# Grouped-query values computed feature-major with normalized transposed probabilities, and the tile turns moved inside the projection

## The chip, the cores and the metric

The kernel runs on one core of one Trainium2 chip. The metric is the device time of one execution in microseconds (us).

## What is computed

One inference step of a two-layer trunk on 128 context tokens and 512 latent tokens, five tiles of 128 tokens, width 1024, all in float32. What bears on the change:

```python
# per layer
xm   = rmsnorm(h, norm1) * (1.0 + sc1) + sh1
proj = xm @ w_in                                   # qkv, gates, q/k/v of the branches, 4 x 1024 merge gates
# branch d: grouped-query attention, 4 query heads, 2 key/value heads, head width 64
s  = einsum('bqgrd,bkgd->bgrqk', q, k) * scale
p  = softmax(s)
o_d = einsum('bgrqk,bkgv->bqgrv', p, v)            # latent rows read 128 cached keys and 512 latent keys
up = einsum('btnw,nwd->btnd', [o_a, o_b, o_c, o_d], w_branch)
merged = sum_n sigmoid(mgate_n) * up_n
h  = h + g1 * (merged @ w_out)
h  = h + g2 * hier_moe(...)                        # then the next layer
```

Branch b is differential attention (two softmaxes per head, one subtracted from the other), branch a a gated DeltaNet, branch c a spatial-gating mixer.

## The kernel before

The engines are programmed by hand, with counting semaphores; each engine runs its instructions in the order in which the program writes them. A layer is a row of blocks: the input projection, the DeltaNet, the attention, and a block with the merge, the routing and the experts. The experts' block of layer 0 ends with the residual sum, the norm and the input projection of layer 1.

**Input projection** (`project_all`). VectorE multiplies a tile's rows by the reciprocal of their norm (`scale_tile`, L454 and L457); TensorE turns the tile, eight 128x128 transposes (`turn_tile`, L400); ScalarE copies the eight blocks out of PSUM with the modulation's scale and shift (`copy_turned`, L443) and raises `nt_done`. The first chunk of `w_in` makes five items, one for each tile; an item is eight matmuls of 413 columns (L419, `project`). Item i needs the turned and copied tile i. TensorE turns tile i+1 just before it projects item i. ScalarE empties even items (L450) after its last copy of a turned tile, VectorE odd ones (L470). Between the chunks TensorE computes halves of modulation rows from `ada_w` (L268); their weights are loaded by the SP queue into one slot in `load_later_chunks`, behind eight small loads of rows (L254, L257) and the store of `h` (L367). In the block between the layers this runs once `fused` has reached all five tiles, that is, after VectorE has added the experts' output to the last tile (`fuse`, L2220 to L2222). There ScalarE multiplies one gathered row by its weight (`weigh`, L2034), squares for the norm (`std_of`, L436 and L437) and copies turned tiles, in the order that the program writes.

**Attention.** For each of the five tiles eight heads follow, `HEADS = (0, 1, 2, 3, 4, 6, 5, 7)`: 0 to 3 are differential heads, 4 to 7 grouped-query heads, in the pairs (4, 6) and (5, 7), of which the first reads key/value head 0 and the second key/value head 1. A pair's scores are computed together (L1325). Then VectorE takes the maximum (L1495), ScalarE the exponentials with their sum (L1418), VectorE the reciprocal (L1513); for differential heads VectorE combines the two softmaxes (L1507 to L1510). TensorE turns the probabilities in blocks of 128 keys, five for a latent tile (`turn_p`, L1340), ScalarE copies them into `PT` (L1431), and TensorE multiplies them with the values (`values`, L1356), with a block of `PT` stationary and 64 value columns moving. VectorE writes the 128x64 result times the reciprocal sum into `o_all` (`outputs`, L1519). Between these TensorE has a filler, matmuls of the merge gates (L589), four per latent head, whose results ScalarE stores (L607). `turn_p` of a grouped-query head waits for the exponentials alone.

**Merge.** TensorE turns `o_all`, eight blocks a tile (L1804), ScalarE copies them to `oT` (L1968), and 64 parts follow: two matmuls of a branch's up-projection (L1816), ScalarE's sigmoid of the gates read back from DRAM (L1976), VectorE's product (L2062), GpSimd's sum (L2249, L2252). The gates' load is L1702, the branch weights' load L1695, both on the SP queue.

## Time and profile before

| | |
|---|---|
| median of 3 runs | 2430.07 us (2427.24 to 2430.79) |
| the profiled execution, its own time | 2430.09 us |
| its span, first to last instruction | 2428.0 us |
| TensorE busy, share of the span | 2236.0 us, 92% |
| VectorE, ScalarE, GpSimd busy | 36%, 24%, 23% |
| mean granted clock of TensorE | 0.966 of full |

The span is cut nowhere: the profile is one execution from its first instruction to its last, and 2.1 us of its own time lie around the span. A busy share is an average over stages, so what one stage is worth has to be read in that stage, from the order of its instructions and the waits before them. In the trace a float32 matmul stands as two TensorE instructions, a transpose as one; in the order of the program below each stands as one. Times of layer 0 and layer 1 are those of the same code run twice.

### The profile page before, as it was taken

The page shows a single profiled execution, that of the slowest core. Times are in us where ns is not written, and L with a number is a line of the kernel's source. Part 1 is how long each engine was busy: PE and PEld are TensorE (multiplying, and loading weights), DVE is VectorE, ACT ScalarE, POOL GpSimd, SP SyncE. Part 2 cuts the span into 40 slices and gives each one's busy share as a digit, 9 for nine tenths or more (in the row PEclk, how much of TensorE's full clock was granted, in tenths as well). Part 3 has the DMA queues.
Part 4 walks back from the last instruction along what each step waited for, and adds up shares of the span by engine and source line. Part 5 has one row for each costly group of instructions (what it writes and reads, how often), then busy time and mean ns, then how long its engine had stood idle before and what let it go on. Part 6 is the DMA issues. An engine that isn't in the chain of part 4 may idle for free. (4 is left out here: it accounts for less than half of the span.)

```text
span 2428.0 us, 32473 instructions
## 1 busy us (share of the span) xinstructions
PE 2236.0 (92%) x12852; PEld 1362.1 (56%) x12852; DVE 864.6 (36%) x1715; ACT 572.6 (24%) x1166; POOL 566.8 (23%) x588
## 2 busy tenths in 40 slices
PE   4999999999999998899869999999999989969992
PEld 2555677776776654333245556777767766533330
DVE  0000555555444435011140008455644433331114
ACT  3100231113444411111140003112144443111112
POOL 0000202325000621555210002033420026045541
PEclk8999999999999998899979999999999999979996
DMA  9242212113110935989674312112211157169855
GB/s 357 106 168 70 60 57 68 53 41 102 36 51 33 361 130 218 363 313 349 215 254 156 119 22 85 57 54 67 80 58 34 34 203 278 46 256 376 314 180 181
DMA packets 188917, 364.57 MB, mean 150 GB/s; under 512 B 54416, under 2 KB 129872, under 8 KB 175072
## 3 DMA queue, kind: packets, MB, share of 16 engines
q1 hardware_dynamic: 135072, 201.44, 24.0%
q0 software_dynamic: 39168, 136.39, 14.8%
q10 hardware_dynamic: 14528, 24.69, 3.1%
q8 instruction: 102, 1.67, 0.3%
q14 instruction: 47, 0.39, 0.1%
HBM read 427.85 MB, written 54.10 MB: 198 GB/s over the span
## 5 line engine op out<-in xcount | busy, mean ns | idle before, releaser
L589 PE MATMUL psum<-arena,h 128*128 128x320 f32 x2048 | 615.8, 442 | 9.6 <-ACT h L607 6.6
L589 PEld LDWEIGHTS psum<-arena,h 128*128 128x128 f32 x2048 | 368.5, 191 | 146.0 <-ACT h L607 10.9
L419 PE MATMUL psum<-arena 128*128 128x413 f32 (+3 forms) x1184 | 387.4, 488 | 0.0
L419 PEld LDWEIGHTS psum<-arena 128*128 128x128 f32 x1184 | 209.3, 191 | 170.1 <-issue 170.1
L1923 PE MATMUL psum<-arena 128*64 128x512 f32 x1152 | 264.0, 612 | 11.3 <-DMA arena<-in_moe_w,wrow 8.9
L1662 POOL DMA_INDIRECT arena<-in_moe_w,wrow x144 | 143.1, 993 | 231.1 <-DVE wrow L2155 187.8
L1923 PEld LDWEIGHTS psum<-arena 128*64 128x64 f32 x1152 | 83.1, 140 | 167.2 <-issue 164.0
L1816 PE MATMUL psum<-arena 128*128 128x320 f32 x512 | 138.8, 433 | 6.3 <-DVE arena L2062 3.3
L1827 PE MATMUL psum<-arena 128*128 128x512 f32 x320 | 140.5, 594 | 0.0
L470 DVE COPY arena<-psum 128x413 f32<-128x413 f32 (+2 forms) x36 | 17.6, 489 | 333.4 <-PE psum L419 332.3
L1946 PE MATMUL psum<-arena 128*64 128x512 f32 x576 | 131.4, 598 | 0.9 <-ACT arena L2020 0.9
L1816 PEld LDWEIGHTS psum<-arena 128*128 128x128 f32 x512 | 97.0, 190 | 47.6 <-DVE arena L2062 4.3
L1495 DVE TENSOR_REDUCE small<-psum 128x1 f32<-128x640 f32 (+1 forms) x120 | 82.2, 712 | 113.8 <-PE psum L1325 113.7
L2207 DVE TENSOR_TENSOR small<-small,psum 128x256 f32<-128x256 f32 x36 | 21.9, 610 | 274.6 <-ACT small L2011 274.6
L1157 POOL TENSOR_TENSOR arena<-arena 128x1280 f32<-128x1280 f32 x2 | 5.8, 2892 | 476.0 <-ACT arena L925 476.0
L2249 POOL COPY arena<-arena 128x320 f32<-128x320 f32 x32 | 14.3, 453 | 423.5 <-DVE arena L2062 423.5
L1418 ACT ACTIVATE arena<-psum,small 128x640 f32<-128x640 f32 (+1 forms) x120 | 84.1, 704 | 78.1 <-DVE small L1495 78.1
L450 ACT ACTIVATE arena<-psum 128x413 f32<-128x413 f32 (+2 forms) x38 | 20.4, 545 | 347.6 <-PE psum L419 347.6
L2062 DVE TENSOR_TENSOR arena<-arena,psum 128x320 f32<-128x320 f32 x128 | 62.1, 488 | 102.5 <-ACT arena L1976 100.2
L1827 PEld LDWEIGHTS psum<-arena 128*128 128x128 f32 x320 | 59.7, 190 | 69.2 <-issue 68.9
L1356 PE MATMUL psum<-arena 128*128 128x64 f32 x672 | 89.9, 278 | 5.0 <-ACT arena L1431 5.0
L1356 PEld LDWEIGHTS psum<-arena 128*128 128x128 f32 x672 | 81.6, 191 | 17.1 <-ACT arena L1431 9.5
(320 smaller groups left out, 2738.6 us busy)
## 6 DMA issues: line engine op xcount, KB each, us to landing
arena<-in_ada_w SPq DMA_DIRECT2D x24, 2048.0 KB, 11.6
h<-in_w_in SPq DMA_DIRECT2D x32, 1024.0 KB, 5.4
gate_rows<-h SPq DMA_DIRECT2D x128, 160.0 KB, 1.8
arena<-gate_rows SPq DMA_DIRECT2D x16, 1280.0 KB, 10.4
y_rows<-arena ACTq DMA_DIRECT2D x72, 256.0 KB, 6.5
arena<-in_w_in SPq DMA_DIRECT2D x8, 1652.0 KB, 8.2
arena<-in_w_branch SPq DMA_DIRECT2D x16, 512.0 KB, 9.9
arena<-mod_rows SPq DMA_DIRECT2D x16, 512.0 KB, 7.3
```

Of the source, the lines that this page charges most:

```text
L419: ins = nc.tensor.matmul(psum[:, 4 + i % 4, 0:w], lhs, rhs, start=(k == 0), stop=(k == KD - 1))
L589: ins = nc.tensor.matmul(psum[:, gate_bank(i), 0:HT], gw[c % 2][:, k, f:f + P], gate_xt[:, k, half:half + HT], start=(k == 0), stop=(k == ...
L1356: ins = nc.tensor.matmul(o_ps, PT[i % 2][:, k, :], val, start=(k == 0), stop=(k == nkt - 1))
L1418: own.send(nc.scalar.activation(E2[i % 2][:, u, 0:nk], bank(2 * (n % 2), 2)[:, 0:nk], ACT.Exp, bias=mx[:, n % 2:n % 2 + 1], accum_out=lsm[ ...
L1495: own.send(vec.tensor_reduce(mx[:, n % 2:n % 2 + 1], bank(2 * (n % 2), 2)[:, 0:nk], AX.X, ALU.max, negate=True), B["mx"])
L1662: nc.gpsimd.indirect_dma_start(out=wup[u % NS][:, i * 2048:(i + 1) * 2048], out_offset=None, in_=rows, in_offset=bass.IndirectOffsetOnAxis ...
L1816: ins = nc.tensor.matmul(psum[:, 4 + i % 4, 0:HT], wbr[slot][:, k, f * P:(f + 1) * P], oT[:, 2 * n + k, half * HT:(half + 1) * HT], start= ...
L1827: ins = nc.tensor.matmul(psum[:, i % 2, :], mT[:, k, t * P:(t + 1) * P], wout[:, k, c * 512:(c + 1) * 512], start=(k == 0), stop=(k == KD ...
L1923: ins = nc.tensor.matmul(psum[hf * HS:(hf + 1) * HS, 2 + j % 2, :], xgT[:, j % 2, c0:c0 + HS], w13[:, :, k, :], start=(k == 0), stop=(k == ...
L1946: ins = nc.tensor.matmul(psum[hf * HS:(hf + 1) * HS, 4 + 2 * (j % 2) + c, :], hT[:, c0:c0 + HS], w2[:, k, c * 512:(c + 1) * 512], start=(k ...
L2062: own.send(vec.tensor_tensor(pr[:, i % 2, 0:HT], sg[:, i % 2, :], psum[:, 4 + i % 4, 0:HT], ALU.mult), M["prod"])
L2207: vec.tensor_tensor(hid.rearrange("p (k q) -> p q k", k=2), sgx.rearrange("p (q k) -> p q k", k=2), psum[:, 2 + j % 2, 256:512].rearrange( ...
```

## The change

Four things are changed.

1. `project_all`: item i is issued as five matmuls, then the turn of tile i+1, then the other three matmuls. Before, the turn stood ahead of the item.
2. Attention, grouped-query heads: after the reciprocal VectorE makes `inv`, the identity times the reciprocal sum per row; the turn of the probabilities is a matmul with the exponentials stationary and `inv` moving, so that what comes out is turned and normalized. It waits for `comb`, VectorE's `inv`. The values of a pair are computed together after its second head: for each block of keys two matmuls with 64 value columns stationary and the 128 columns of a block of `PT` moving, one for each key/value head, into the lower and the upper 64 partitions of one result. It is copied to `o_all` as it is, features by tokens.
3. Merge: TensorE turns six blocks of a tile, ScalarE copies six, and VectorE copies the grouped-query part (128x1280) to `oT` at the start of the merge. `w_branch` of that branch is loaded in two halves, by key/value head, to fit the new order of features; its first part waits for both loads and for the copy.
4. Between the layers: `weigh(t+1)` stands behind `std_of(t)` for tiles from 1 on, the copy of turned tile t directly after, and VectorE scales tile t right after it has fused it, where it fused tile t+1 first before. In the last layer the order is as it was.

```diff
             def project_all(pe, S, turned):
...
-                if turned <= i + 1 < NT:
-                    turn_tile(pe, S, i + 1)
...
-                project(i)
+                project(i, 0, 5)
+                if i + 1 < NT:
+                    turn_tile(pe, S, i + 1)
+                project(i, 5, KD)
...
                     def turn_p(i):
                         t, j = att_items[i]
-                        if j < H:
-                            pe.wait_ge(B["comb"], t * H + j + 1)
-                        else:
-                            pe.wait_ge(B["e"], units_of[i][-1] + 1)
+                        pe.wait_ge(B["comb"], i + 1)
                         if i:
                             pe.wait_ge(B["pt_done"], i)
-                            pe.wait_ge(B["o_done"], i)
+                            pe.wait_ge(B["o_done"], outs_of(i))
                         for k in range(1 if t == 0 else 5):
-                            ins = tr(bank(4, 2)[:, k * P:(k + 1) * P], E2[i % 2][:, 0, k * P:(k + 1) * P], ident)
+                            to, e = bank(4, 2)[:, k * P:(k + 1) * P], E2[i % 2][:, 0, k * P:(k + 1) * P]
+                            if j < H:
+                                ins = tr(to, e, ident)
+                            else:
+                                ins = nc.tensor.matmul(to, e, inv[:, i % 2, :], start=True, stop=True)
...
                             else:
-                                kv = (j - H) // 2
-                                val = (vcd if t and k == 0 else ptok[:, k, C_VD:C_VD + 128])[:, kv * DK:(kv + 1) * DK]
-                            ins = nc.tensor.matmul(o_ps, PT[i % 2][:, k, :], val,
-                                                   start=(k == 0), stop=(k == nkt - 1))
+                                val = vcd if t and k == 0 else ptok[:, k, C_VD:C_VD + 128]
+                                for kv in range(2):
+                                    rows = slice(kv * DK, (kv + 1) * DK)
+                                    ins = nc.tensor.matmul(o2_ps[rows, :], val[:, rows], PT[(i - 1 + kv) % 2][:, k, :],
+                                                           start=start, stop=stop)
...
-                        if i:
+                        if i and closes[i - 1]:
                             values(i - 1)
...
                             own.tell(vec.reciprocal(r[:, 0:1], sums[:, 0:1]), B["rl"])
+                            if i >= 2:
+                                v.wait_ge(B["pt_ps"], i - 1)
+                            own.send(vec.tensor_scalar(inv[:, i % 2, :], ident, r[:, 0:1], None, ALU.mult), B["comb"])
...
+                        else:
+                            at = 768 + P * HEADS[H::2].index(j - 2)
+                            own.send(vec.tensor_copy(o_all[:, t, at:at + P], o2_ps), B["o_done"])
...
+                    if n < H - 1:
+                        sp.dma_start(wbr[i % 4], src.rearrange("a (k p) n -> p (a k) n", p=P)).then_inc(wM[i % 4], 16)
+                    else:
+                        for kv in range(2):
+                            sp.dma_start(wbr[i % 4][kv * DK:(kv + 1) * DK], src[:, kv * P:(kv + 1) * P, :]
+                                         .rearrange("a (k d) n -> d (a k) n", d=DK)).then_inc(wM[i % 4], 16)
...
                 def turn(t):
-                    for k in range(KD):
+                    for k in range(KD - 2):
...
                 weigh(0)
+                weigh(1)
                 for t in range(NT):
-                    if t + 1 < NT:
-                        weigh(t + 1)
                     std_of(t)
-                    if t >= 1 and not last:
-                        copy_turned(act, own, X, t - 1)
+                    if last:
+                        if t + 2 < NT:
+                            weigh(t + 2)
+                    else:
+                        if t >= 1 and t + 1 < NT:
+                            weigh(t + 1)
+                        copy_turned(act, own, X, t)
...
             def merge_vector(v):
+                own.send(vec.tensor_copy(oT[:, KD - 2:, :].rearrange("p k (t q) -> p t k q", t=NT),
+                                         o_all[:, :, 768:].rearrange("p t (k q) -> p t k q", k=2)), M["gqa_in"])
...
                     if t < NT:
                         fuse(t)
-                    if t >= 1:
-                        if last:
+                    if last:
+                        if t >= 1:
                             final_rows(t - 1)
-                        else:
-                            scale_tile(v, own, X, t - 1)
+                    elif t < NT:
+                        scale_tile(v, own, X, t)
```

`closes[n]` is true for differential heads and for the second head of a pair, and `outs_of(n)` counts the results written by the heads ahead of n.

The order of TensorE in the attention, latent tile, heads 3, 4, 6, 5, before (L1325 scores, L1356 values, L589 filler, L1340 turn of probabilities):

```order
L1325 MATMUL psum<-arena 128x512 x2
L1325 MATMUL psum<-arena 128x128 x2
L1356 MATMUL psum<-arena 128x64 x5
L589 MATMUL psum<-arena,h 128x320 x4
L1340 MATMUL psum<-consts,arena 128x128 x5
L589 MATMUL psum<-arena,h 128x320 x2
L1356 MATMUL psum<-arena 128x64 x5
L589 MATMUL psum<-arena,h 128x320 x2
L1340 MATMUL psum<-consts,arena 128x128 x5
```

The same engine now, from the turn of one pair's second head to that of the next (L1331 scores, L1347 the turn as a matmul, L1365 values, L591 filler):

```order
L1347 MATMUL psum<-arena 128x128 x5
L591 MATMUL psum<-arena,h 128x320 x2
L1365 MATMUL psum<-arena 64x128 x10
L591 MATMUL psum<-arena,h 128x320 x2
L1347 MATMUL psum<-arena 128x128 x5
L1331 MATMUL psum<-arena 128x512 x2
L1331 MATMUL psum<-arena 128x128 x2
L591 MATMUL psum<-arena,h 128x320 x4
L1347 MATMUL psum<-arena 128x128 x5
```

The values of two heads stand in one row of ten, 64 partitions high and 128 columns wide, and no values stand behind the scores.

TensorE at the head of the first projection, before (L292 turns the modulation rows, L400 a tile, L419 projects):

```order
L292 MATMUL psum<-consts,arena 128x128 x4
L400 MATMUL psum<-consts,arena 128x128 x8
L419 MATMUL psum<-arena 128x413 x8
L400 MATMUL psum<-consts,arena 128x128 x8
L419 MATMUL psum<-arena 128x413 x8
```

and now:

```order
L292 MATMUL psum<-consts,arena 128x128 x4
L419 MATMUL psum<-arena 128x413 x5
L400 MATMUL psum<-consts,arena 128x128 x8
L419 MATMUL psum<-arena 128x413 x8
L400 MATMUL psum<-consts,arena 128x128 x8
```

The turn of tile 1 has moved behind five matmuls of item 0; the row of eight behind it holds the last three of item 0 and the first five of item 1.

ScalarE between the layers, before (L2034 weighs a gathered row, L436 and L437 the norm, L443 copies a turned tile):

```order
L2034 ACTIVATE arena<-arena,small 128x1024 x2
L436 ACTIVATE arena,small<-h 128x1024
L437 ACTIVATE small<-small 128x1
L2034 ACTIVATE arena<-arena,small 128x1024
L436 ACTIVATE arena,small<-h 128x1024
L437 ACTIVATE small<-small 128x1
L443 ACTIVATE arena<-psum,small 128x128 x8
L2034 ACTIVATE arena<-arena,small 128x1024
```

and now (L2057 weighs, L438 and L439 the norm, L445 copies):

```order
L2057 ACTIVATE arena<-arena,small 128x1024 x2
L438 ACTIVATE arena,small<-h 128x1024
L439 ACTIVATE small<-small 128x1
L445 ACTIVATE arena<-psum,small 128x128 x8
L438 ACTIVATE arena,small<-h 128x1024
L439 ACTIVATE small<-small 128x1
L2057 ACTIVATE arena<-arena,small 128x1024
L445 ACTIVATE arena<-psum,small 128x128 x8
```

The weighing of tile 2 has moved behind the copy of turned tile 0 and the norm of tile 1.

## Rows read from the trace of the kernel before

**Rows 1.** Timeline, TensorE, one pair of latent heads (start us, us, instruction, [idle before <-releaser]):
```profile
1821.80 1.33 PE L1356 MATMUL psum<-arena 128*128 128x64 f32 x10
1822.97 2.37 PE L589 MATMUL psum<-arena,h 128*128 128x320 f32 x8
1825.18 0.71 PE L1340 MATMUL psum<-consts,arena 128*128 128x128 f32 x5
1825.72 1.24 PE L589 MATMUL psum<-arena,h 128*128 128x320 f32 x4
...
1826.80 1.22 PE L1356 MATMUL psum<-arena 128*128 128x64 f32 x10
...
1827.86 1.30 PE L589 MATMUL psum<-arena,h 128*128 128x320 f32 x4
```

**Rows 2.** Timeline, TensorE, products of 128 by 128 with 128 columns (DeltaNet):
```profile
1665.09 0.39 PE L896 MATMUL psum<-arena 128*128 128x128 f32 x2
1665.32 0.39 PE L894 MATMUL psum<-arena 128*128 128x128 f32 x2
```

**Rows 3.** Timeline, TensorE, products in the array's row halves, and the filler behind:
```profile
1644.31 1.16 PE L826 MATMUL psum<-arena 64*128 64x128 f32 x16 [0.47 <-DVE arena L1143]
1645.40 1.34 PE L589 MATMUL psum<-arena,h 128*128 128x320 f32 x4
```

**Rows 4.** Timeline, TensorE, alternating column halves, 18 moving columns (routing):
```profile
2150.21 2.33 PE L1894 MATMUL psum<-arena 128*64 128x18 f32 x40 [10.24 <-DVE arena L2172]
```

**Rows 5.** The page's groups, alternating column halves, 512 moving columns (busy us, mean ns):
```profile
L1923 PE MATMUL psum<-arena 128*64 128x512 f32 x1152 | 264.0, 612 | 11.3 <-DMA arena<-in_moe_w,wrow 8.9
```

**Rows 6.** Timeline, VectorE behind the scores of the next tile's first head:
```profile
1841.65 0.15 DVE L1513 RECIPROCAL small<-small 128x1 f32<-128x1 f32 x1
```

**Rows 7.** Timeline, TensorE, values of the last pair's first head, layer 1:
```profile
1958.70 1.33 PE L1356 MATMUL psum<-arena 128*128 128x64 f32 x10 [1.72 <-ACT arena L1431]
```

**Rows 8.** Timeline, the merge's start, ScalarE before its first sigmoid:
```profile
1980.00 1.28 ACT L1976 ACT_TABLE_LOAD   x1 [4.42 <-DMA arena<-gate_rows]
```

**Rows 9.** Timeline, turns and projection in steady state, TensorE and ScalarE:
```profile
1249.68 1.04 PE L400 MATMUL psum<-consts,arena 128*128 128x128 f32 x8
...
1250.56 5.71 PE L419 MATMUL psum<-arena 128*128 128x413 f32 x16
1250.82 2.90 ACT L443 ACTIVATE arena<-psum,small 128x128 f32<-128x128 f32 x8 [2.16 <-PE psum L400]
...
1256.11 1.04 PE L400 MATMUL psum<-consts,arena 128*128 128x128 f32 x8
```

**Rows 10.** Timeline, the first projection: ScalarE, TensorE, and SP's next load:
```profile
36.05 2.90 ACT L443 ACTIVATE arena<-psum,small 128x128 f32<-128x128 f32 x8 [26.77 <-DVE small L300]
...
46.52 1.97 PE L400 MATMUL psum<-consts,arena 128*128 128x128 f32 x8 [10.87 <-DVE arena L457]
...
79.96 0.37 SPq L361 DMA_DIRECT2D arena<-in_w_in  x1
```

**Rows 11.** Timeline, between the layers, all engines:
```profile
1225.61 1.06 ACT L436 ACTIVATE arena<-h 128x1024 f32<-128x1024 f32 x1 [0.50 <-DVE h L2222]
...
1227.12 1.15 ACT L2034 ACTIVATE arena<-arena,small 128x1024 f32<-128x1024 f32 x1
...
1229.65 0.75 DVE L457 TENSOR_SCALAR arena<-h,small 128x1024 f32<-128x1024 f32 x1
...
1237.05 6.38 PE L419 MATMUL psum<-arena 128*128 128x413 f32 x16
...
1245.76 0.34 SPq L254 DMA_DIRECT2D arena<-in_ada_b  x1
...
1249.89 0.43 SPq L262 DMA_DIRECT2D arena<-in_ada_w  x1
```

**Rows 12.** Timeline, TensorE, the first modulation half after item 4:
```profile
1268.17 1.93 PE L268 MATMUL psum<-arena,cond 128*32 128x256 f32 x32
```

**Rows 13.** DMA issues from 1249 to 1266 us (KB each, us from issue to landing):
```profile
arena<-in_ada_w SPq DMA_DIRECT2D x1, 2048.0 KB, 13.6
```

More of the change, by code:

```diff
@@ L404, in project_all, with project @@
         def project_all(pe, S, turned):
-            def project(i):
+            def project(i, k0, k1):
                 n, kind, x0, x1, x2 = items[i]
                 first = i == 0 or items[i - 1][0] != n
-                if first:
+                if first and k0 == 0:
                     pe.wait_ge(S[f"w{n % 3}"], 16 * (n // 3 + 1))
-                if i >= 4:
+                if i >= 4 and k0 == 0:
                     pe.wait_ge(S["evac_a"] if i % 2 == 0 else S["evac_v"], (i - 4) // 2 + 1)
-                for k in range(KD):
+                for k in range(k0, k1):
                     if kind == "feat":
@@ L419, in project @@
                     ins = nc.tensor.matmul(psum[:, 4 + i % 4, 0:w], lhs, rhs, start=(k == 0), stop=(k == KD - 1))
[L420 removed]
+                if k1 == KD:
+                    ins.then_inc(S["proj_ps"], 1)
             for t in range(turned, 1):
@@ L1230, in build @@
             osq, oss, gng = ar(QPRE, NT, 256), ar(QPRE + 1280, NT * H), ar(QPRE + 1300, DK)
+            inv = ar(QPRE + 1364, 2, P)
             ATT_HEAD = (3 * KD, 3 * KD, 3, 7)
@@ L1241, in build @@
             o_ps = psum[:, 5, P:P + DK]
+            o2_ps = psum[:, 5, 2 * P:3 * P]
+            closes = [j < H or n % 2 == 1 for n, (t, j) in enumerate(att_items)]
+            outs_of = lambda n: sum(closes[:n])
             with nc.Block() as block:
@@ L1513, in combine @@
                             own.tell(vec.reciprocal(r[:, 0:1], sums[:, 0:1]), B["rl"])
+                            if i >= 2:
+                                v.wait_ge(B["pt_ps"], i - 1)
+                            own.send(vec.tensor_scalar(inv[:, i % 2, :], ident, r[:, 0:1], None, ALU.mult), B["comb"])
                     def outputs(i):
                         t, j = att_items[i]
[L1517 to L1520 removed]
+                        v.wait_ge(B["o_ps"], outs_of(i + 1))
+                        if j < H:
+                            at = 256 + j * DK
+                            own.send(vec.tensor_scalar(o_all[:, t, at:at + DK], o_ps, rl[:, i % 2, 0:1],
+                                                       None, ALU.mult), B["o_done"])
+                        else:
+                            at = 768 + P * HEADS[H::2].index(j - 2)
+                            own.send(vec.tensor_copy(o_all[:, t, at:at + P], o2_ps), B["o_done"])
                     def normalize_a(t):
@@ L1546, in _ @@
                             combine(i)
-                        if i:
+                        if i and closes[i - 1]:
                             outputs(i - 1)
@@ L1802, in turn @@
                         pe.wait_ge(M["tr_done"], t - 1)
-                    for k in range(KD):
+                    for k in range(KD - 2):
                         ins = nc.tensor.transpose(bank(2 * (t % 2), 2)[:, k * P:(k + 1) * P],
@@ L1811, in branch_up @@
                     if i % PARTS == 0:
-                        pe.wait_ge(wM[slot], 16 * (i // PARTS // 4 + 1))
+                        pe.wait_ge(wM[slot], (32 if n == H - 1 else 16) * (i // PARTS // 4 + 1))
+                        if n == H - 1:
+                            pe.wait_ge(M["gqa_in"], 1)
                     if i >= 4:
@@ L1967, in merge_scalar @@
                     act.wait_ge(M["tr_ps"], t + 1)
-                    own.tell(nc.scalar.activation(oT[:, :, t * P:(t + 1) * P],
-                                                  bank(2 * (t % 2), 2).rearrange("p (k t) -> p k t", k=KD), ACT.Copy),
-                             M["tr_done"])
+                    own.tell(nc.scalar.activation(oT[:, 0:KD - 2, t * P:(t + 1) * P],
+                                                  bank(2 * (t % 2), 2)[:, 0:(KD - 2) * P]
+                                                  .rearrange("p (k t) -> p k t", k=KD - 2), ACT.Copy), M["tr_done"])
                 for i, (n, c, f, half) in enumerate(gparts):
```

19 lines of the change are left out of this document (7 added, 12 removed).

## The prediction

> **What bounds the kernel now.** I read the page first: TensorE is busy for 92% of the span, so an edit counts where it changes TensorE's own work or a wait of TensorE. Then I read the timeline in the four places that the change touches. In the attention, one pair of grouped-query heads shows TensorE back to back: values, filler, turn, filler, values again [rows 1]; the reader should see that each start follows the last at the length of the work, so here the instructions themselves are the price. The one real hole is at the end of a layer, where the values of the last pair's first head wait 1.72 us for ScalarE's copy, which stands behind two table loads [rows 7]. At the start of the merge ScalarE has nothing to do until the gates arrive from DRAM [rows 8]. In the projection the turned tile's copy takes 2.90 us and lies wholly under the 5.55 us of the item before [rows 9]. The first projection starts late, as tile 1 is turned ahead of item 0 and waits for its rows [rows 10], and between the layers the order of ScalarE and VectorE decides [rows 11], with a load of modulation weights behind it [rows 12, 13].
>
> **The change, part by part.**
>
> *Turn as a product.* A turn of five blocks takes 0.54 us from its start to the next instruction, 1825.18 to 1825.72 [rows 1], five instructions. As a float32 product each block is two. Rows of the same shape, 128x128 stationary and 128 columns moving, start 0.23 us apart for one product [rows 2]; five take 1.12 us. That is 0.58 us more a head, 1.15 a latent pair.
>
> *Values.* The two heads of a pair cost 1.17 and 1.06 us [rows 1], 2.23 together. They become ten products, 20 instructions, with 64 columns stationary in alternating halves and 128 moving. The trace has no such row. From below: alternating halves with almost nothing moving step at 2.33/40, about 0.055 us an instruction with the last one's tail taken off [rows 4], so 1.1 us for 20. From above: if the halves did not run at the same time, each would step as in rows 2, 0.115 us, 2.3 us and more with the edges. The nearest row is of row halves, 128 columns moving: 16 instructions and both edges take 1.09 us, 1644.31 to 1645.40 [rows 3], so 20 take about 1.33. With 512 columns moving, column halves do run together: 264.0 us over 1152 instructions is 0.229 us each, where the same 512 columns alone need about twice that by the 320 columns of the filler, 0.276 us in rows 1 [rows 1, 5]. I take 1.33. A latent pair then changes by 1.15 - 2.23 + 1.33 = +0.25 us, eight pairs a layer +2.0.
>
> *Waits in the attention.* Values of the last pair's first head no longer stand ahead of the four filler matmuls, so the 1.72 us [rows 7] are covered by them: -1.7 a layer. The turn now waits for `inv`. Where the next head is a differential one, VectorE reduces two maxima first and reaches the reciprocal at 1841.65 [rows 6], with `inv` some 0.5 us later, about when TensorE would be at the turn without the values: 0.15 us at three such places. In the other heads VectorE is ahead. The small blocks of the context tile change by a tenth or two in the other direction. A layer's attention comes to +2.0 - 1.7 + 0.3, say +0.5; two layers +1.1 us. VectorE's added instruction and its shorter output copy lie beside TensorE's filler; with the filler used up they would cost some 0.5 us a head.
>
> *Merge.* 20 fewer transposes and a shorter copy end earlier, but ScalarE waits 4.42 us for the gates [rows 8] and TensorE waits behind it: zero. VectorE's copy of 1280 columns stands in the same hole. The branch weights' extra load is queued after the first three gate loads, and its branch comes after 24 parts: zero. If the gates came 4 us earlier, both would show.
>
> *Projection, the middle turn.* Before, a tile's turn comes every 6.43 us, 1249.68 to 1256.11, and the copy has the whole item as cover [rows 9]. Now the turn of tile i+1 starts after five of eight matmuls, 3.47 us; the copy ends 4.04 us after the turn's start (1250.82 + 2.90 - 1249.68), while TensorE needs 0.88 for the turn and 2.08 for three matmuls, and then waits for the copy, with 0.15 us to wake. A step is 3.47 + 4.04 + 0.15 = 7.66 us, 1.23 more, at four steps. Item 4 also needs the bank that ScalarE empties only after its last copy: 0.5 us more. What is gained is the start. In the first projection item 0 can begin at 38.95 [rows 10]; its five matmuls are done before tile 1 is ready at 46.52, even at half clock. With the turn at full clock the copy ends at 50.56, item 1 starts at 50.7, item 4 at 50.7 + 3 x 7.66 + 0.5 = 74.2, the chunk ends at 79.7, against 79.96: -0.2 us. If the clock has fallen back to 1.2 GHz in the wait it is +1.
>
> *Between the layers.* Tile 0 is fused at 1225.61; the norm takes 1.5 us, the scaling about 1.0 [rows 11], so the turn starts at 1228.1 where scaling stood at 1229.65, behind tile 1's fusing. The clock is low there (a turn took 1.97 us against 1.04 [rows 9, 10]), the copy ends at 1233.1 and item 0 starts at 1233.2, not 1237.05: 3.8 us early. Its five matmuls take 3.5 us at full, 6.9 at half clock; I take 5.2. Then 4.04 us to the copy's end and steps of 7.66: items 1 to 4 start at 1242.6, 1250.3, 1257.9, 1266.1, and the chunk ends at 1271.7, 3.5 us later than before [rows 12]. Worse is what hangs on ScalarE's new order. Tile 4 is weighed after the norm of tile 3, which now stands behind the copy of turned tile 2, and that ends at 1242.6 + 3.5 + 4.0 = 1250.1; norm 1.5, weighing 1.2, fusing 3.8: all tiles are fused at 1256.7, not 1245.7. The SP queue sends the load of the modulation half 4.1 us later, behind eight row loads and the store of `h` [rows 11], and it lands 13.6 us after its issue [rows 13]: 1274.4. TensorE needs it right after item 4, where it now waits 2.7 us. It resumes at 1274.5 instead of 1268.17: **+6.3 us**.
>
> *Sum.* 1.1 + 6.3 - 0.2 = +7.2 us on the profiled execution's 2430.09 us (span 2428.0 and 2.1 around it), which is the median of the runs within 0.02: 2437.3 us, 0.30% more. A difference of 0.2%, 4.9 us, is about what a measurement of this kernel can tell from none.
>
> A rule speaks against the value products. The rows show column halves overlapping at 512 moving columns [rows 5], and none at 128. The Trainium skill, "TensorE: Matmul & The Clock Gate", section on packing small matmuls, says that a load of the stationary operand overlaps running matmuls only when the row group differs, and both column halves use the same rows. By it the overlap would be lost, as in the third rival; row 5's pace is against it there.
>
> **The rivals.**
>
> 1. *Not slower by more than 0.2%: the values are cheaper.* The halves switch without edges and step as in rows 4: 1.07 us a pair, 0.26 less, 16 pairs, -4.2: 2433.1 us. It decides from 1.18 us a pair down. For it: rows 5 run within a few percent of full overlap. Against: rows 3 have edges of about 0.2 us.
> 2. *The modulation load isn't what ends last.* If it lands within 10.8 us, or all tiles are fused 2.7 us sooner, only the late chunk counts, +3.5: 2434.5 us. Against: 4.6 MB stand in that queue in both kernels.
> 3. *Column halves do not run together at 128 columns.* 20 instructions at 0.115 us and 0.24 of edges, 2.54 us, 1.2 more, 16 pairs: 2456.7 us.
> 4. *The clock falls* to 1.2 GHz in the new waits of 1.2 and 2.7 us. For it: after 10.87 us idle it was low [rows 10]. Against: the 1.72 us hole [rows 7] is followed by an instruction group of usual length, 1.33. Price, one turn and a few matmuls at half speed: +1.8, 2439.1 us.
> 5. *Faster.* Rivals 1 and 2 together give 2430.4; with a little more gain at the first projection than I count it is below the kernel before.
>
> **How the numbers follow.** Forecast 0.48, rival 1 0.15, rival 2 0.12, rival 3 0.07, rival 4 0.06, rival 5 and what I have overlooked 0.12. Slower is 0.48 + 0.07 + 0.06 = 0.61, the same 0.27, faster 0.12. The forecast's own range is 2434.5 to 2441. The range for 8 in 10 takes in rivals 1, 2 and 4 and part of the bound from above on the values, and leaves out rival 3 and most of rival 5: 2430.5 to 2446.
>
> **What would show it.** Value products of a pair from first to next instruction near 1.33 us (1.1 by rival 1, 2.5 by rival 3); turns of 1.1 us; no wait of 1.7 us at the last pair; in the projection four waits of about 1.2 us a layer for ScalarE's copy; between the layers item 0 at 1233, SP's load of modulation weights near 1260.9 and a wait of TensorE for it (shift all by the attention's change). If item 4 of layer 1 ends earlier than before, or that load lands before TensorE asks, the largest term is wrong.

## The result, and the profile after

| | before | the changed kernel |
|---|---|---|
| median | 2431.1 us (2427.24 to 2435.14, 6 runs) | 2440.44 us (2437.68 to 2442.88, 6 runs) |
| span of the profiled execution | 2428.0 us | 2437.7 us |

The ratio is 1.0037, with a 95% interval of 1.0027 to 1.0048: 0.37% slower, 9.0 us by the ratio (9.3 by the medians). The forecast was 2437.3 us, 0.30% slower. To see where the 9.7 us between the two spans lie, I took the start of the same instruction in both timelines at a dozen places; what the changed kernel needs more from one place to the next is:

```
                                              more than before, us
first projection, to its modulation half           +0.33
to the first scores of layer 0                     +2.36
attention of layer 0, to its last filler           +0.22
to the first sigmoid of layer 0                    -0.27
merge, routing, experts of layer 0                 -1.87
from the first fused tile to layer 1's chunk 1     +9.66
DeltaNet of layer 1, to the first scores           -0.63
attention of layer 1, to its last filler           +0.22
to the first sigmoid of layer 1                    -0.15
all behind it                                      -0.17
```

One stage holds all of it; the others add up to nothing. Of the +2.36, 2.25 lie in the attention's preparation ahead of its first scores, which the change leaves alone; the first scores of layer 0 start at 595.69 us here, and at 592.22 and 593.15 us in two of the kernels below that share this code. Of the 2.25, 1.66 are the granted clock: behind a wait of 2.24 us it was 0.58 here, and at this place it fell in no other kernel:

```profile
579.11 1.46 PE L1289 MATMUL psum<-arena 128*128 128x320 f32 x4 [2.24 <-DVE arena L1488]
580.36:584.40 4.04, 4.04 (x14) 3.17 (x13) 0.77 (x2) 1.15 (x3) 3.73 (x5) 0.58 0.00 0
```

So this row is scatter between kernels. The -1.87 of the merge and the experts is scatter too: all ten kernels below are shorter there than the kernel before, by 1.3 to 4.4 us, the one with the old merge by 1.3.

"The first fused tile" stands, here and below, for the start of VectorE's first fusing instruction between the layers, 1221.78 us before and 1222.55 now. One trace is behind each such number: the four kernels with the old order there and the turn ahead of its item take 46.3 to 47.3 us from this place to L268.

**Between the layers.** The timeline of TensorE, ScalarE and the SP queue after the change, against [rows 11, 12]:

```profile
1228.97 1.97 PE L400 MATMUL psum<-consts,arena 128*128 128x128 f32 x8 [23.26 <-DVE arena L459]
...
1233.99 6.24 PE L419 MATMUL psum<-arena 128*128 128x413 f32 x10 [3.05 <-ACT arena L445]
...
1240.07 1.04 PE L400 MATMUL psum<-consts,arena 128*128 128x128 f32 x8
...
1241.15 2.90 ACT L445 ACTIVATE arena<-psum,small 128x128 f32<-128x128 f32 x8 [4.66 <-PE psum L400]
...
1247.67 1.04 PE L400 MATMUL psum<-consts,arena 128*128 128x128 f32 x8
...
1251.70 3.73 PE L419 MATMUL psum<-arena 128*128 128x413 f32 x10 [0.91 <-ACT arena L445]
1255.28 1.04 PE L400 MATMUL psum<-consts,arena 128*128 128x128 f32 x8
...
1258.16 0.34 SPq L254 DMA_DIRECT2D arena<-in_ada_b  x1
...
1262.29 0.43 SPq L262 DMA_DIRECT2D arena<-in_ada_w  x1
...
1267.46 5.79 PE L419 MATMUL psum<-arena 128*128 128x413 f32 x16 [1.47 <-ACT arena L452]
...
1273.28 0.37 SPq L361 DMA_DIRECT2D arena<-in_w_in  x1
...
1277.23 3.29 PE L268 MATMUL psum<-arena,cond 128*32 128x256 f32 x32 [3.98 <-DMA arena<-in_ada_w]
```

Read it from the top. Item 0 starts 3 us earlier than before. Then a tile takes 7.61 us (1247.67 to 1255.28) where it took 6.43 [rows 9], with a wait of 0.91 us for ScalarE's copy in each. The last row is the expensive one: TensorE stands still for 3.98 us until the modulation weights are in, and then the 32 matmuls that took 1.93 us [rows 12] take 3.29. The view by windows tells why (us, busy time and count of each engine, granted clock, DMA share, GB/s):

```profile
1262.00:1273.00 11.00, 9.53 (x33) 5.14 (x32) 1.25 (x3) 3.71 (x10) 0.00 (x0) 1.00 0.98 371
1273.00:1277.20 4.20, 0.25 (x1) 0.00 (x0) 0.00 (x0) 0.52 (x1) 0.00 (x0) 0.93 1.02 381
1277.20:1280.40 3.20, 3.17 (x32) 1.38 (x32) 0.00 (x0) 0.00 (x0) 0.00 (x0) 0.56 0.82 271
```

The granted clock is 1.00 ahead of the wait and 0.56 behind it: TensorE works there at its lower level, 1.2 GHz. And the DMA engines are busy the whole time from the load's issue to its end. From 1273.28 us on they also carry the next chunk of `w_in` (L361), which the queue sends when the first chunk is computed; in the kernel before that was at 1268.27, after the modulation weights had landed.

**In the attention.** TensorE around the last pair but one of layer 0, against [rows 1]:

```profile
769.79 1.28 PE L1347 MATMUL psum<-arena 128*128 128x128 f32 x10
770.90 1.24 PE L591 MATMUL psum<-arena,h 128*128 128x320 f32 x4
772.08 1.31 PE L1365 MATMUL psum<-arena 128*64 128x128 f32 x20
773.32 1.34 PE L591 MATMUL psum<-arena,h 128*128 128x320 f32 x4
```

The turn takes 1.11 us (769.79 to 770.90) against 0.54, and the values of a pair 1.24 (772.08 to 773.32) against 2.23. The filler on both sides of the values bears their edges: the four matmuls ahead of them take 1.18 us (770.90 to 772.08), where before they took 1.08 (1825.72 to 1826.80 in [rows 1]), and the four behind some 0.05 more. The groups by line (busy us, mean ns, idle time before them) show the wait of [rows 7] shrunk. Before:

```profile
L1356 PE MATMUL psum<-arena 128*128 128x64 f32 x672 | 89.9, 278 | 5.0 <-ACT arena L1431 5.0
```

and after:

```profile
L1360 PE MATMUL psum<-arena 128*128 128x64 f32 x336 | 44.9, 278 | 0.0
L1365 PE MATMUL psum<-arena 128*64 128x128 f32 x336 | 22.8, 279 | 1.6 <-ACT arena L1440 1.6
```

5.0 us of waiting have become 1.6. The merge still waits for its gates, 5.52 us where it was 4.42 [rows 8], as its copies end that much earlier:

```profile
1989.87 1.28 ACT L1999 ACT_TABLE_LOAD   x1 [5.52 <-DMA arena<-gate_rows]
```

**The first projection**, against [rows 10]:

```profile
39.62 6.10 PE L419 MATMUL psum<-arena 128*128 128x413 f32 x10 [3.35 <-ACT arena L445]
...
51.05 3.73 PE L419 MATMUL psum<-arena 128*128 128x413 f32 x10 [0.97 <-ACT arena L445]
...
80.19 1.93 PE L268 MATMUL psum<-arena,cond 128*32 128x256 f32 x32
```

Five matmuls are done early, four steps are longer, and the next stage starts at 80.19 instead of 79.86. In the five kernels with the turn ahead of its item it starts between 79.44 and 80.91, so this difference is within the scatter.

### The profile page after: what moved, and what is told of

It is laid out like the page before. It is cut to its first block and busy times, and to the rows that moved or that the text cites. A ratio compares the mean times of both kernels' runs of the same rounds, so it can differ in the third digit from the quotient of the medians.

```text
span 2437.7 us, 32777 instructions
## 1 busy us (share of the span) xinstructions
PE 2245.6 (92%) x13000; PEld 1364.6 (56%) x13000; DVE 872.6 (36%) x1737; ACT 571.2 (23%) x1166; POOL 566.7 (23%) x588
## 5 line engine op out<-in xcount | busy, mean ns | idle before, releaser
L591 PE MATMUL psum<-arena,h 128*128 128x320 f32 x2048 | 619.9, 445 | 10.4 <-ACT h L609 7.5
L591 PEld LDWEIGHTS psum<-arena,h 128*128 128x128 f32 x2048 | 369.8, 191 | 153.1 <-issue 14.3
L419 PE MATMUL psum<-arena 128*128 128x413 f32 (+3 forms) x1184 | 393.1, 492 | 14.9 <-ACT arena L445 12.1
L419 PEld LDWEIGHTS psum<-arena 128*128 128x128 f32 x1184 | 209.7, 192 | 189.5 <-issue 168.7
L1839 PEld LDWEIGHTS psum<-arena 128*128 128x128 f32 x512 | 98.8, 194 | 47.4 <-issue 7.8
L1850 PEld LDWEIGHTS psum<-arena 128*128 128x128 f32 x320 | 59.7, 190 | 69.2 <-issue 68.9
L2228 DVE COPY arena<-psum 128x1024 f32<-128x1024 f32 x36 | 44.1, 1225 | 126.0 <-PE psum L1969 126.0
L2280 POOL TENSOR_TENSOR arena<-arena 128x320 f32<-128x320 f32 x96 | 82.7, 862 | 22.4 <-DVE arena L2090 22.2
## 6 DMA issues: line engine op xcount, KB each, us to landing
arena<-in_w_out SPq DMA_DIRECT2D x4, 2048.0 KB, 17.7
```

The source lines that it names most:

```text
L419: ins = nc.tensor.matmul(psum[:, 4 + i % 4, 0:w], lhs, rhs, start=(k == 0), stop=(k == KD - 1))
L591: ins = nc.tensor.matmul(psum[:, gate_bank(i), 0:HT], gw[c % 2][:, k, f:f + P], gate_xt[:, k, half:half + HT], start=(k == 0), stop=(k == ...
L1839: ins = nc.tensor.matmul(psum[:, 4 + i % 4, 0:HT], wbr[slot][:, k, f * P:(f + 1) * P], oT[:, 2 * n + k, half * HT:(half + 1) * HT], start= ...
L1850: ins = nc.tensor.matmul(psum[:, i % 2, :], mT[:, k, t * P:(t + 1) * P], wout[:, k, c * 512:(c + 1) * 512], start=(k == 0), stop=(k == KD ...
L2228: vec.tensor_copy(yv[:, j % 2, :], bank(4 + 2 * (j % 2), 2)).then_inc(X["y_v"], 1)
L2280: own.send(nc.gpsimd.tensor_tensor(dst, dst, pr[:, i % 2, 0:HT], ALU.add), M["sum"])
```

## The experiments

Ten kernels ran, in three groups, each group beside the kernel before on one chip. Ratios are compared below, since the medians of the kernel before differ by up to 2.3 us from chip to chip. "Part 1" to "part 4" are those of the section on the change.

**The attention and the merge alone.** Parts 1 and 4 undone:

```diff
+                if turned <= i + 1 < NT:
+                    turn_tile(pe, S, i + 1)
...
-                project(i, 0, 5)
-                if i + 1 < NT:
-                    turn_tile(pe, S, i + 1)
-                project(i, 5, KD)
+                project(i, 0, KD)
```

and the old order of ScalarE and VectorE between the layers.

> The change's attention and merge parts alone: the tile turns stand ahead of the items again and the order of ScalarE and VectorE between the layers is the old one. Theory A (the loss is at the projection between the layers): within 1.5 us of the kernel before, ratio 1.0000 to 1.0006, with the attention of each layer 0.2 us longer and no wait of TensorE for ScalarE's turned tiles. Theory B (the products that took the place of transposes and the paired values cost the time): 8 to 9 us slower than before, as the full change.

Measured: 2428.35 us against 2429.15, ratio 0.9996 (0.9987 to 1.0005). The attention and the merge, most of the change's lines, are worth nothing that can be measured, and the whole loss lies in parts 1 and 4. The attention of each layer took 0.2 us more, as expected.

**Part 1 without part 4**: the turn in the middle of an item, with the old order between the layers (the part of the diff in `merge_scalar` and `merge_vector` undone).

> The full change with the old order of ScalarE and VectorE between the layers; the middle turn stays. Theory A: about 6 us slower than before. Item 0 starts near 1235.5 us of the old clock of events instead of 1234, four waits of 1 us stay, all tiles are fused some 8 us earlier than in the full change, so the modulation half lands before TensorE asks for it and that wait of 4 us and the slow clock behind it are gone. Theory C (the new order of the two engines causes the whole loss): no slower than before by more than 1 us.

Measured: ratio 1.0019 (1.0010 to 1.0028). TensorE between the layers:

```profile
1250.04 3.73 PE L419 MATMUL psum<-arena 128*128 128x413 f32 x10 [0.97 <-ACT arena L445]
1253.61 1.04 PE L400 MATMUL psum<-consts,arena 128*128 128x128 f32 x8
...
1265.80 5.79 PE L419 MATMUL psum<-arena 128*128 128x413 f32 x16 [1.41 <-ACT arena L452]
1271.51 1.93 PE L268 MATMUL psum<-arena,cond 128*32 128x256 f32 x32
```

Four waits for the copy, but the load was issued at 1251.46, nothing waits for it, and the clock stays up (1.93 us). From the first fused tile to L268 it takes 52.9 us, before 46.4: +6.5 from the uncovered copies alone. Theory A's 6 us stand between that and the 4.6 us of the ratio; theory C is refuted.

**Part 4 without part 1**: the turn ahead of its item again, with the new order between the layers.

> The full change with the turn ahead of the item again; the new order between the layers stays. Theory A: 4 to 5 us slower than before. The waits for ScalarE's copy are gone, the chunk ends about 1 us late, and the modulation half lands some 8 us later than before, so a wait of 2 to 3 us is left. Theory D (the middle turn with its uncovered copy causes the whole loss): no slower than before by more than 1 us.

Measured: ratio 1.0031 (1.0019 to 1.0043).

```profile
1271.18 3.32 PE L268 MATMUL psum<-arena,cond 128*32 128x256 f32 x32 [4.31 <-DMA arena<-in_ada_w]
```

Now the copies are covered, but the tiles are fused late, the load is issued at 1256.22, TensorE waits 4.31 us for it and finds the low clock: +5.7 us to L268, +1.4 within it. By the ratio it is 7.5 us (4.6 to 10.4). Theory A had the cause, and in the stage too small a size: 4 to 5 us, with a wait of 2 to 3 and no word of the clock. Each part alone costs 6.5 to 7.1 us and both together 9.7, not 13.6: TensorE that comes late to the load waits less for it.

**The load first.** The changed kernel, with the load of the modulation half ahead of the row loads and the store:

```diff
+            load_ada_half(sp, layer, 2, 0, slotN, S["aw"])
             load_ada_rows(sp, layer, 2, 3, biasN, "norm2", gainN, S["rows_in"])
             sp.dma_start(h_rows, h[:, :, :]).then_inc(S["h_out"], 16)
-            load_ada_half(sp, layer, 2, 0, slotN, S["aw"])
```

> The full change with one thing moved: the SP queue sends the load of the modulation half ahead of the eight row loads and the store of h. Theory A: TensorE's wait of 4 us for it between the layers and the matmuls at half clock behind it (1.4 us) are gone, so 5 us faster than the full change and 4 us slower than before. Theory D: the wait only hides behind ScalarE's copies, less than 2 us faster than the full change.

Measured: ratio 1.0012 (1.0003 to 1.0021).

```profile
1251.39 0.37 SPq L262 DMA_DIRECT2D arena<-in_ada_w  x1
1251.80 0.51 SPq L254 DMA_DIRECT2D arena<-in_ada_b  x1
...
1266.40 1.93 PE L268 MATMUL psum<-arena,cond 128*32 128x256 f32 x32
```

The wait and the low clock are gone, and with them 0.25% of the time, 6 us; from the first fused tile to the next chunk it takes 5.9 us less. That shows both: the load's landing was on the path, and the clock fell with that wait, as nothing else near it was changed. The load now lands 7.4 us after its issue, and the rows and the store behind it keep nobody waiting in this stage:

```profile
arena<-in_ada_w SPq DMA_DIRECT2D x1, 2048.0 KB, 7.4
```

**The turn after two matmuls:**

```diff
-                project(i, 0, 5)
+                project(i, 0, 2)
                 if i + 1 < NT:
                     turn_tile(pe, S, i + 1)
-                project(i, 5, KD)
+                project(i, 2, KD)
```

> The changed kernel, with the turn of the next tile after two matmuls of an item, not after five. Theory A (of the changed kernel's loss, the part in the chunk is ScalarE's copy that has only three matmuls as cover): six matmuls, 4.16 us, and the turn, 0.88, now cover the 4.04 us from the turn's start to the copy's end. The waits of 0.91 us for L445 between the layers and of 0.97 in the first projection are gone, a step is 6.5 to 6.7 us instead of 7.60, the first chunk of layer 0 ends 2 to 3 us earlier than 80.19, and between the layers the load of the modulation half is issued some 2 us earlier, because the copies come sooner; TensorE still waits for it, 4 to 6 us. Time 4 us below the changed kernel, so 2434 to 2437 beside a kernel before of 2429 to 2431, ratio about 1.002. Theory B (the step is long because each turn in the middle of an item breaks the stream of matmuls): the step stays above 7.2 us and the time within 1.5 us of the changed kernel.

Measured: 2435.81 us, ratio 1.0018 (1.0009 to 1.0027). Theory A held:

```profile
1241.02 1.09 PE L400 MATMUL psum<-consts,arena 128*128 128x128 f32 x8
1241.95 5.71 PE L419 MATMUL psum<-arena 128*128 128x413 f32 x16
1247.65 1.09 PE L400 MATMUL psum<-consts,arena 128*128 128x128 f32 x8
...
1270.79 3.64 PE L268 MATMUL psum<-arena,cond 128*32 128x256 f32 x32 [5.71 <-DMA arena<-in_ada_w]
```

A step is 6.63 us, 0.2 more than the 6.43 of [rows 9]. The 0.2 aren't the turn's place: in this kernel's first projection a step is 6.43 us (61.46 to 67.89). Between the layers each turn waits that little for VectorE's scaling of its tile, which ends at 1247.59 us where the turn starts at 1247.65. So turning in the middle of an item costs no more than turning ahead of it, if six matmuls follow instead of three. The first projection gained 1.6 us, less than expected; of the two kernels below with the same code there, one ends it at 78.23 us and the other, in which item 1 took 7.70 us instead of 6.15, at 79.70. What TensorE gained between the layers it partly gave back to the load, whose wait grew to 5.71 us; the load itself was issued 3.8 us sooner after the first fused tile than in the changed kernel, not 2.

**VectorE scales the probabilities.** The kernel before's projection, the change's attention, but the rows of exponentials are multiplied by the reciprocal sum and the turn is five transposes again:

```diff
-                            own.send(vec.tensor_scalar(inv[:, i % 2, :], ident, r[:, 0:1], None, ALU.mult), B["comb"])
+                            own.send(vec.tensor_scalar(E_[:, 0, 0:nk], E_[:, 0, 0:nk], r[:, 0:1], None, ALU.mult), B["comb"])
...
-                                ins = nc.tensor.matmul(to, e, inv[:, i % 2, :], start=True, stop=True)
+                                ins = tr(to, e, ident)
```

> The kernel before's projection and order between the layers, with the attention of the change but for one thing: VectorE multiplies the exponentials of a grouped-query head (128x640) by the reciprocal sum, and the turn is five transposes again, not five products with the scaled identity. Theory A (TensorE's own instructions are the price in the attention): a turn takes 0.54 us instead of 1.11, 32 latent heads in two layers, so 0.57 x 32 = 18 us less than the kernel with the change's attention alone (2428.35): 2410 to 2413, ratio 0.992 to 0.994. Theory B (VectorE becomes the bound: its pass over 640 columns of exponentials takes longer than its 0.1 to 0.2 us over the identity, and TensorE waits for it before each turn): the waits before turns are 0.4 us and more at each of the 32 heads and the time is 2418 to 2428. Theory C (other work takes up what is gained, as the filler is the same and what follows waits for a DMA): TensorE waits at the merge's start for the gates that much longer, and the time is 2420 or more.

Measured: 2413.18 us, ratio 0.9928 (0.9915 to 0.9942), 17.5 us faster than before. VectorE and TensorE at a pair's second head:

```profile
759.18 0.55 DVE L1519 TENSOR_SCALAR arena<-arena,small 128x640 f32<-128x640 f32 x1
...
762.75 0.71 PE L1343 MATMUL psum<-consts,arena 128*128 128x128 f32 x5
763.29 0.70 PE L590 MATMUL psum<-arena,h 128*128 128x320 f32 x2
```

The turn takes 0.54 us (762.75 to 763.29). VectorE's 0.55 us ends three microseconds before that turn; TensorE's whole wait for it, over all such turns, is 0.4 us in the groups by line. Theory A, then: the attention is bound by TensorE's instructions, and a normalization on VectorE, which is busy for 36% of the span, costs nothing. This beats both kernels.

**The same with a mended projection.** As the last, with the change's parts 1 and 4, the turn after two matmuls and the load first.

> As the run that scales the rows, but with the change's order in the projection and between the layers, the turn after two matmuls, and the load of the modulation half ahead of the row loads. Theory A: the first projection gains 2 us, between the layers nothing is gained or lost within 2 us against the kernel before, as the late load and the uncovered copy are both taken away: 2407 to 2412, 1 to 4 us below the run with the old orders. Theory B (any turn inside an item costs more than it brings, as that item's chunk ends later): slower than the run with the old orders by 2 us or more.

Measured: 2412.04 us, ratio 0.9923 (0.9909 to 0.9936). And **with the old order of ScalarE and VectorE between the layers**:

> As the run before this, but with the kernel before's order of ScalarE and VectorE between the layers. Theory A (the early start of item 0 is worth something between the layers when the copies are covered): this is 1 to 3 us slower than the run before it, at the boundary alone: item 0 starts 3 us later. Theory B (ScalarE's work on the last tiles decides there, not the start of item 0): the two agree within 1 us, or this one is faster, with all tiles fused earlier and the modulation half issued earlier.

Measured: 2413.34 us, ratio 0.9922 (0.9909 to 0.9936). The times of these three can't be told apart. The timelines can, in the stage itself. From the first fused tile to L268 it takes 46.3 us with the old projection, 45.5 with both parts mended and 48.2 with part 1 mended and part 4 undone. By these single traces part 4's early start is worth 2.7 us against part 1 alone, once neither copy nor load is in its way. The 0.8 us of both together against the kernel before's projection is within the scatter of 1 us, and by the medians neither is shown.

**Halves one after the other.** The changed kernel, the same 20 value instructions in another order:

```diff
-                        for k in range(nkt):
+                        for kv, k in [(kv, k) for kv in range(2) for k in range(nkt)] if j >= H else [(0, k) for k in range(nkt)]:
```

> The changed kernel, with the ten value products of a pair in another order: first the five blocks of keys of one key/value head, into the lower 64 partitions, then the five of the other, where the change alternates block by block. The same instructions, the same shapes. Theory A (the halves of the array work at the same time, which only alternation allows): a pair's group no longer takes 1.24 us from its start to the next instruction but 2.3 to 2.5, as each of the 20 instructions steps at the 0.115 us of a full product of 128 columns; 16 latent pairs, so 17 to 20 us more than the changed kernel, 2456 to 2462. Theory B (products of this size step at 0.06 us because of their 64 columns, in whatever order; then the halves are not what makes them cheap): 1.24 us still, and the time of the changed kernel, 2439 to 2442.

Measured: 2449.78 us, ratio 1.0077 (1.0063 to 1.0091), 9.7 us more than the changed kernel by the ratios. Theory A had the direction, and was too high:

```profile
773.77 1.78 PEld L1364 LDWEIGHTS psum<-arena 128*64 128x64 f32 x20 [0.44 <-ACT arena L1439]
773.77 2.02 PE L1364 MATMUL psum<-arena 128*64 128x128 f32 x20
775.72 0.30 PEld L591 LDWEIGHTS psum<-arena,h 128*128 128x128 f32 x2 [0.17 <-issue]
```

where the changed kernel has

```profile
772.08 1.07 PEld L1365 LDWEIGHTS psum<-arena 128*64 128x64 f32 x20 [0.44 <-ACT arena L1440]
```

A pair's values take 1.95 us (773.77 to 775.72), 0.71 more, at 16 pairs 11.4 us. Alternation is what makes the halves overlap over the whole group, their weight loads as well (PEld: 20 loads in 1.07 against 1.78 us). The starts of the single instructions tell where theory A was too high. They lie 0.109 us apart from 773.93 to 774.48 and again from 774.86 to 775.52, and only some 0.05 us apart between: two rows of ten, each stepping at 0.109 us after its first start, of which the second begins at 774.48 while the first runs on to 774.81. In the changed kernel the same two rows lie side by side from the start (772.08 and 772.08, 772.24 and 772.24, 772.35 and 772.35). So a product in one half steps as a full one does (1.11 us for the ten instructions of a turn), as theory A said, and what it left out is that the second half starts some four steps before the first has ended. Which half a start belongs to the trace doesn't say; that is read from the spacing. The Trainium skill, "TensorE: Matmul & The Clock Gate", section on what happens when a matmul is issued, says that the time of a weight load goes by its column count. This run's records agree in direction, 0.19 us for a load of 128 columns (L1347) and 0.14 for one of 64 (L1364), but the step is about the same for both.

**The product turn alone.** The kernel before, with grouped-query turns as products with the scaled identity; values head by head, as before:

```diff
+                            if j < H:
+                                ins = tr(to, e, ident)
+                            else:
+                                ins = nc.tensor.matmul(to, e, inv[:, i % 2, :], start=True, stop=True)
```

> The kernel before with one piece of the change: the turn of a grouped-query head is the product with the scaled identity, and its result is copied out unscaled; values stay head by head, 64 columns moving, and all else is as before. Theory A (that piece costs TensorE its full length, and the paired values pay for it): a turn takes 1.11 us, 0.57 more, at 32 latent heads, so 18 us more than before, 2447 to 2451, ratio 1.0065 to 1.008. Theory B (part of it stands in time in which TensorE waited anyway, or is hidden by the filler): under 12 us more, ratio below 1.005.

Measured: 2449.41 us, ratio 1.0073 (1.0059 to 1.0086): 17.7 us, as theory A has it. With the first experiment this splits the attention's zero into its two halves: the product turn costs 0.73%, and the paired values give back 0.77%.

## Why the prediction was right, and where it was off

**The mechanism and the sign were right; the largest term was too small.** Predicted was +6.3 us between the layers, measured +9.66. By the steps of the prediction, with the 0.77 us by which the first tile was fused later taken off:

- Item 0 was put at 1233.2 and started at 1233.99 - 0.77 = 1233.2. Exact.
- Its five matmuls were given 5.2 us, a middle between full and half clock. They took 6.08 (1233.99 to 1240.07), the low clock for most of it (0.58 on average). The 0.9 us too little reach the load as 0.6: it was put at about 1260.9 and issued at 1262.29 - 0.77 = 1261.5. +0.6.
- A step of 7.66 us measured 7.61, by two errors that cancel: the 0.15 us for waking, which no row shows, were 0.05 (copy's end at 1251.65, matmul at 1251.70), and the five matmuls behind the wait took 3.58 us, not 3.47. The 0.5 us at item 4 were right (wait 1.47 instead of 0.91), and so was the late fusing through ScalarE's new order.
- The landing was taken from [rows 13] as 13.6 us and took 14.9. +1.3. That row's 13.6 is the lowest of the five kernels in which the load lands before the next chunk's load is sent, 13.6 to 14.6. In the four where that load (L361) is sent before it lands it took 14.9 to 15.0. The prediction had the chunk end, and with it that load, 2.7 us ahead of the landing, and gave it no price. No run separates its share from the scatter.
- The clock: rival 4 had it falling in the new waits, at a chance of 0.06, and it came on top of the forecast instead of in its place. The text argued against it because it had not fallen after 1.72 us [rows 7]. It stayed up after the waits of 0.91 to 1.47 us and fell in that of 3.98, and the 32 matmuls behind it took 1.37 us more. The step that failed there was to let one short wait stand for a longer one. Whether the 2.7 us that the prediction expected would have been enough, the traces leave open: behind waits of 2.2 to 2.7 us elsewhere it is found at either level.

Together 6.3 + 0.6 + 1.3 + 1.4 = 9.6, against 9.66.

**The attention** was given +0.5 us a layer and took +0.22. The values of a pair were taken at 1.33 us with both edges, from the row halves of [rows 3]. They measured 1.24, and with the 0.14 us by which the filler on both sides is longer 1.38, so 1.33 was about right and rival 1, which needed 1.18 or less, is refuted. What was off are the waits: TensorE was to wait 1.4 us a layer less than before (-1.7 + 0.3), and in the attention of layer 1 it waits 1.8 us less (2.83 against 4.65). The turn was right at 1.11 us. The 1.7 us a layer of the last pair's wait were right: 5.0 - 1.6 = 3.4 us in two layers. VectorE's `inv` was rightly put beside the filler; the page's groups give TensorE 0.4 us of waits for it in all.

**Merge** at zero: held, and the wait for the gates is the cover that was named. **First projection**: -0.2 predicted, +0.33 measured, both within the scatter. The turn of tile 1 began at 46.90, not at 46.52, and item 1 at 51.05, not 50.7; item 4 took 5.7 us (74.47 to 80.19), not 5.5.

**Rival 3** (the column halves don't run together, +19 us) is refuted by the 1.24 us, and by the run with the halves one after the other. The rule of the Trainium skill that spoke for it ("TensorE: Matmul & The Clock Gate", section on packing small matmuls), that a weight load overlaps running matmuls only where the row group differs, doesn't describe these rows: both halves use all rows, and 20 pairs of load and product took 1.24 us. The measurement decides.

**Rival 2** (the load isn't what ends last) is refuted by the run with the load first, which gained 6 us. Its price for the late chunk alone, +3.5, was sound: there L268 starts 50.1 us after the first fused tile, 3.75 more than before.

With rivals 1 and 2 rival 5, a faster kernel, falls as well.

The total was +7.2 and the spans differ by 9.7: the boundary's term was short by 3.4, and everything else, put at +0.9, came to nothing. The two misses go in opposite directions, and that the total is nearer than its largest term is luck.

## What to carry over

Before a turn, a copy or a load is moved, write down its whole chain to its consumer and ask whether the work left behind it is longer than that chain: here the turn itself, 0.88 us, and three matmuls, 2.08 us, stood where 4.04 us from the turn's start to the copy's end had to be covered, and six matmuls did it. Where the order of an engine changes, follow it also to the queue that waits for its last step; that load cost more than the waits on the engine did. And an operation that is folded into a TensorE instruction is free only if it doesn't double that instruction: on a kernel that TensorE bounds, the scaling belonged on VectorE.

## What the runs showed of the hardware

- The granted clock stayed at 1.00 over the waits of 0.9 to 1.7 us in the projections and the attention and was 0.50 to 0.56 after waits of 3.98 to 5.71 us, in four kernels. Each such fall added 1.4 to 1.7 us to the 32 matmuls that followed. Between them it went either way: 0.58 behind 2.24 us and 0.50 behind 2.29 us (before the attention's scores and in the merge of layer 0, changed kernel), 1.00 behind 2.27 us (at the same place, the product turn alone) and behind 2.35 us (the merge, the attention alone).
- With 128 moving columns an instruction of a column half follows the last of its half after 0.109 us, about as in a full product (0.11). Alternating, both halves run side by side and 20 instructions take 1.24 us; one half after the other they take 1.95 and overlap for some four steps. The full-width filler on both sides is longer by 0.14 us together.
- A float32 product of 128x128 by 128 takes two instructions and 0.22 us, a transpose of the same block one and 0.11; normalizing in the turn therefore doubles it.
- A load of 2 MB took 13.6 to 15.0 us behind a store of 2.5 MB and 7.4, 7.6 and 9.6 us ahead of it, in the three kernels with that order; the store then took 12.9 to 13.1 us instead of 8.6 to 10.0.
